# Input weights in contiguous chunks, output weights cast on ScalarE, and new places in the engines' lists, for a fused attention and retention block on eight cores

### Which function is being tuned?

```python
D_MODEL, BATCH, SEQ, DEPTH = 1024, 16, 4096, 1
SPLIT_SIZES = [512, 512, 512, 512, 8, 512, 512, 512, 512]   # fq fk fv fz ff rq rk rv rz; D_IN = 4104
def reference(x, pre_norm_gain, w_in, fox_forget_bias, w_out, post_norm_gain):
    u = rms_norm(x, pre_norm_gain[0])
    proj = jnp.einsum('bsd,de->bse', u, w_in[0])
    fq, fk, fv, fz, ff, rq, rk, rv, rz = jnp.split(proj, split_points, axis=-1)
    # logit[t,s] = q_t.k_s/sqrt(64) + c[t] - c[s], c = cumsum(log_sigmoid(ff + bias)); causal softmax over 4096
    fox = forgetting_attention(fq, fk, fv, ff + fox_forget_bias[0]) * silu(fz)
    # rotary q, k; per chunk of 64: (q k^T * decay) v + q state; state = decay * state + k^T v; group norm
    ret = retention(rq, rk, rv) * silu(rz)
    out = jnp.einsum('bse,ed->bsd', jnp.concatenate([fox, ret], -1), w_out[0])
    return x + rms_norm(out, post_norm_gain[0])
```

### What does the change do?

The host cuts the four pieces of the input matrix out and stacks them as `w_ch`, 4096 rows of 1024 columns, so that a chunk of 128 rows is one contiguous block of 512 KB; before, a chunk was 128 parts of 4,096 bytes, one from each row of 16,416 bytes. The eight output chunks are cast by ScalarE, with a semaphore of its own. The modelled landing of the chunks, by which loads and casts are placed in the lists, goes from 12 + 1.9 j to 28 + 2.4 j, and the start of TensorE's modelled clock from 12.5 to 27. Thirteen lags of the table are new, listed here by their old and new values: ev 0.1 to 0.05, fke 0.1 to 1.3, fqe 0.1 to 0.7, qsw2 1.2 to 1.8, rt 3.0 to 3.3, xm 5.3 to 5.6, xl 7.4 to 8.6, x3 14.0 to 12.8, sd 0.1 to 0.7, og 1.2 to 0.9, om 1.0 to 2.2, xr 6.21 to 6.81, ogate 5.0 to 5.6.

```diff
--- before.py
+++ after.py
@@ -32,7 +32,7 @@
 
 
 
-LAG = {"ev": 0.1, "ea": 0.1, "qsw": 0.2, "ffa": 0.1, "lf": 2.0, "cume": 0.05, "cumv": 1.5, "fke": 0.1, "fqe": 0.1, "qsw2": 1.2, "fve": 0.1, "fzt": 0.05, "fzg": 1.8, "rke": 0.7, "rkp": 2.7, "rqe": 0.1, "rqp": 1.5, "rt": 3.0, "kdp": 2.8, "cs": 1.8, "rve": 0.65, "rzt": 0.05, "rzg": 1.2, "xt": 0.1, "xs": 4.4, "xm": 5.3, "xn": 6.5, "xl": 7.4, "x3": 14.0, "sd": 0.1, "gn1": 0.4, "gn2": 4.0, "sta": 0.7, "stc": 1.5, "osq": 0.05, "og": 1.2, "om": 1.0, "of": 2.8, "ys": 4.7, "xr": 6.21, "mt": 0.2, "ep": 0.3, "fzgate": 2.2, "ogate": 5.0}
+LAG = {"ev": 0.05, "ea": 0.1, "qsw": 0.2, "ffa": 0.1, "lf": 2.0, "cume": 0.05, "cumv": 1.5, "fke": 1.3, "fqe": 0.7, "qsw2": 1.8, "fve": 0.1, "fzt": 0.05, "fzg": 1.8, "rke": 0.7, "rkp": 2.7, "rqe": 0.1, "rqp": 1.5, "rt": 3.3, "kdp": 2.8, "cs": 1.8, "rve": 0.65, "rzt": 0.05, "rzg": 1.2, "xt": 0.1, "xs": 4.4, "xm": 5.6, "xn": 6.5, "xl": 8.6, "x3": 12.8, "sd": 0.7, "gn1": 0.4, "gn2": 4.0, "sta": 0.7, "stc": 1.5, "osq": 0.05, "og": 0.9, "om": 2.2, "of": 2.8, "ys": 4.7, "xr": 6.81, "mt": 0.2, "ep": 0.3, "fzgate": 2.2, "ogate": 5.6}
 
 
 def make_consts(seq_len):
@@ -335,7 +335,7 @@
     landed = []
     chunks = [(piece, kc) for piece in PIECES for kc in range(1 if piece == "ff" else 8)]
     for j, (piece, kc) in enumerate(chunks):
-        landed.append(12 + 1.9 * j)
+        landed.append(28 + 2.4 * j)
         arrival[piece] = landed[j]
         at(landed[j], "wc", piece, kc)
         at((0.1, 0.2, 0.3, 4.1, 5.4, 6.7)[j] if j < N_SLOT else landed[j - N_SLOT] + 1.2, "wl", piece, kc)
@@ -347,7 +347,7 @@
     at(51.5, "xn", 4)
     at(52.5, "xl", 5)
     at(53, "xr", 0)
-    clock[0] = 12.5
+    clock[0] = 27.0
     for gi in range(-1, nq + 1):
         if gi == nq:
             g0 = 4 * gi - 4
@@ -382,7 +382,7 @@
     NG = NSEQ * NT
     NQS = NT // 4
     x_d = nc.dram_tensor("x", [NTOK, D_MODEL], F32, kind="ExternalInput").ap()
-    win_d = nc.dram_tensor("w_in", [D_MODEL, D_IN], F32, kind="ExternalInput").ap()
+    wch_d = nc.dram_tensor("w_ch", [4 * D_MODEL, 1024], F32, kind="ExternalInput").ap()
     wout_d = nc.dram_tensor("w_out", [D_MODEL, D_MODEL], F32, kind="ExternalInput").ap()
     g2_d = nc.dram_tensor("g2", [1, D_MODEL], F32, kind="ExternalInput").ap()
     wff_d = nc.dram_tensor("w_ff", [128, 64], F32, kind="ExternalInput").ap()
@@ -417,6 +417,7 @@
     for piece in PIECES:
         for kc in range(1 if piece == "ff" else 8):
             CHUNK[(piece, kc)] = len(CHUNK)
+    N_IN = CHUNK[("o", 0)]
     CAST_AFTER = {}
     for (piece, kc), j in CHUNK.items():
         CAST_AFTER[piece] = j + 1
@@ -496,7 +497,7 @@
         xpd, mpd = sem("xpd"), sem("mpd")
         d_xl = [sem(f"d_xl{k}") for k in range(4)]
         c_w = [sem(f"c_w{k}") for k in range(N_SLOT)]
-        castd = sem("castd")
+        castd, casto = sem("castd"), sem("casto")
         d_x0 = [sem(f"d_x0_{k}") for k in range(4)]
         d_x, d_xr, d_y, d_cs, d_rt = sem("d_x"), sem("d_xr"), sem("d_y"), sem("d_cs"), sem("d_rt")
         d_u = [sem(f"d_u{k}") for k in range(4)]
@@ -535,6 +536,13 @@
             if g == 1:
                 return xd[:, :]
             return gfox[:, 2 * (g - 2):2 * (g - 1), :].rearrange("p a b -> p (a b)")
+
+        def cast(e, j):
+
+            if j < N_IN:
+                e.wait_ge(castd, j + 1)
+            else:
+                e.wait_ge(casto, j - N_IN + 1)
 
         def xd_of(g):
 
@@ -737,7 +745,7 @@
                 elif s[0] == "o":
                     g, half, j = s[1], s[2], s[3]
                     if g == 0 and j == 0 and half == 0:
-                        e.wait_ge(castd, CAST_AFTER["o"])
+                        cast(e, len(CHUNK) - 1)
                     if j == 0 and half == 0:
                         e.wait_ge(d_mt[g % 2], 16 * (g // 2 + 1))
                     proj("o", (g, half), j, bank("o", g, half)[:, :], lambda kc: mixT[:, g % 2, kc, :],
@@ -831,14 +839,19 @@
                     kc = s[2]
                     j = CHUNK[(piece, kc)]
                     if j >= N_SLOT:
-                        e.wait_ge(castd, j - N_SLOT + 1)
+                        cast(e, j - N_SLOT)
                     if piece == "ff":
                         e.dma_start(out=slot(j, 64), in_=wff_d[:, :]).then_inc(c_w[j % N_SLOT], 16)
                     elif piece == "o":
                         e.dma_start(out=slot(j), in_=wout_d[kc * 128:(kc + 1) * 128, :]).then_inc(c_w[j % N_SLOT], 16)
                     else:
-                        e.dma_start(out=slot(j), in_=win_d[kc * 128:(kc + 1) * 128, SRC[piece]:SRC[piece] + 1024]
-                                    ).then_inc(c_w[j % N_SLOT], 16)
+                        r0 = (j - 1) * 128
+                        e.dma_start(out=slot(j), in_=wch_d[r0:r0 + 128, :]).then_inc(c_w[j % N_SLOT], 16)
+                elif s[0] == "wc" and s[1] == "o":
+                    kc = s[2]
+                    j = CHUNK[("o", kc)]
+                    e.wait_ge(c_w[j % N_SLOT], 16 * (j // N_SLOT + 1))
+                    e.activation(out=WO[:, kc, :], in_=slot(j), func=AF.Copy, scale=0.5).then_inc(casto, 1)
                 elif s[0] == "xe" and s[1] % 2 == 0:
                     g = s[1]
                     e.wait_ge(xpd, g + 1)
@@ -876,7 +889,8 @@
                     p = bank("cum", gi)
                     full(e, "cum", gi)
                     if gi == 2:
-                        e.wait_ge(castd, len(CHUNK))
+                        cast(e, N_IN - 1)
+                        cast(e, len(CHUNK) - 1)
                     if q == 0 and gi > 0:
                         e.wait_ge(pvd, FIRST[(gi - 1, 7)] + 2)
                     if gi > 1:
@@ -952,7 +966,7 @@
         def _(e):
             e.memset(nones[:, :], -1.0).then_inc(set_n, 1)
             for s in ORDER:
-                if s[0] == "wc":
+                if s[0] == "wc" and s[1] != "o":
                     piece = s[1]
                     if piece == "ff":
                         e.wait_ge(c_pack, 16)
@@ -962,9 +976,6 @@
                     if piece == "ff":
                         e.tensor_tensor(out=W[:, :, FF:FF + 8], in0=slot(j, 64).rearrange("p (a b) -> p a b", a=8),
                                         in1=ap(pack, 140, 156, [1, 8], [0, 8]), op=ALU.mult).then_inc(castd, 1)
-                    elif piece == "o":
-                        e.tensor_scalar(out=WO[:, kc, :], in0=slot(j), scalar1=0.5, scalar2=None,
-                                        op0=ALU.mult).then_inc(castd, 1)
                     else:
                         c0 = PIECE_DST[piece]
                         if piece == "fqk":
@@ -1265,7 +1276,7 @@
     gain = np.asarray(pre_norm_gain, np.float32)[0].reshape(8, 128).T
     bias = np.broadcast_to(np.asarray(fox_forget_bias, np.float32)[0].reshape(1, FOX_HEADS), (128, FOX_HEADS))
     shared = dict(
-        w_in=win,
+        w_ch=np.ascontiguousarray(np.concatenate([win[:, SRC[p]:SRC[p] + 1024] for p in PIECES[1:5]], axis=0)),
         w_ff=np.ascontiguousarray(win[:, SRC["ff"]:SRC["ff"] + 8].reshape(8, 128, 8).transpose(1, 0, 2).reshape(128, 64)),
         pack=np.ascontiguousarray(np.concatenate([consts.pop("triu"), consts.pop("small"), gain, bias], axis=1)),
         w_out=np.ascontiguousarray(np.asarray(w_out, np.float32)[0]),
```

### What did one profiled run look like?

One profiled execution on the slowest core, in us unless ns is written; L12 is line 12 of the kernel. 1 busy time (PEld: TensorE's weight loads), 2 busy tenths in 40 slices (PEclk: granted clock), 3 DMA queues, 4 the chain that ended last, 5 costly groups with the idle time before them and its releaser, 6 DMA issues.

```text
span 2217.5 us, 57407 instructions; the slowest of 8 cores (2204.9 to 2217.5 us)
## 1 busy us (share of the span) xinstructions
PE 2008.8 (91%) x18752; PEld 999.2 (45%) x18752; DVE 1130.5 (51%) x2986; ACT 1496.4 (67%) x1958; POOL 595.6 (27%) x839
## 2 busy tenths in 40 slices
PE   3578898999999999999998989899999999999997
PEld 2234454545454454444443535454545445444443
DVE  2473746475554644534426564647555464453344
ACT  1133455676777878989973445567677787897995
POOL 0132414141321402302304241414132140230221
PEclk9789999999999999999999999999999999999999
DMA  8952525242332413313314252525233231320212
GB/s 189 203 136 57 126 66 125 59 121 63 90 89 58 102 41 82 89 25 84 83 27 130 78 121 61 120 60 127 62 90 89 68 92 44 83 75 16 65 43 78
DMA packets 248174, 189.24 MB, mean 85 GB/s; under 512 B 201296, under 2 KB 217936, under 8 KB 247888
## 3 DMA queue, kind: packets, MB, share of 16 engines
q1 hardware_dynamic: 241984, 164.56, 29.6%
q10 hardware_dynamic: 5904, 21.01, 4.6%
HBM read 95.34 MB, written 33.55 MB: 58 GB/s over the span
## 4 chain that ended last, share of the span: by engine, by line
PE 67%; DMA 9%; issue 8%; DVE 7%; ACT 5%; POOL 3%; DVEq 0%; SPq 0%; POOLq 0%; ACTq 0%
PE pb L653 32%; PE sc L787 12%; PE O L821 12%; PE pb L720 5%; ACT PT L944 4%; DMA VA<-w_in 3%; PE sc L798 2%; DMA xd<-x 1%; DMA RT<-rot 1%; DMA y<-xd 1%; DVE mm L1074 1%; DMA uT<-xn 1%; DMA gfox<-x 1%; DVE mixed L1173 1%; DVE mm L1072 1%
## 5 line engine op out<-in xcount | busy, mean ns | idle before, releaser
L944 ACT ACTIVATE PT<-sc,B 128x1024 bf16<-128x1024 f32 x896 | 972.9, 1114 | 221.2 <-PE O L821 114.5
L653 PE MATMUL pb<-W,uT 128*128 128x512 bf16 x3072 | 804.5, 386 | 75.9 <-DVE mm L1074 43.0
L821 PE MATMUL O<-VA,PT 128*128 128x65 bf16 x8448 | 429.5, 195 | 23.6 <-ACT PT L944 12.0
L821 PEld LDWEIGHTS O<-VA,PT 128*128 128x128 bf16 x8448 | 338.2, 98 | 222.2 <-issue 176.2
L787 PE MATMUL sc<-QS,K 64*128 64x512 bf16 (+1 forms) x1152 | 405.0, 374 | 29.5 <-ACT PT L944 25.5
L789 PE MATMUL sc<-QSW,K 64*128 64x512 bf16 (+1 forms) x1152 | 406.6, 375 | 0.0
L653 PEld LDWEIGHTS pb<-W,uT 128*128 128x128 bf16 x3072 | 257.3, 99 | 329.6 <-issue 138.0
L1197 POOL TENSOR_TENSOR rot<-mm 128x256 bf16<-128x256 f32 x128 | 93.6, 731 | 1021.4 <-DVE mm L1074 1021.4
L653 PE MATMUL pb<-WO,mixT 128*128 128x512 bf16 x1024 | 265.1, 381 | 3.9 <-DVE mm L1074 3.5
L787 PEld LDWEIGHTS sc<-QS,K 64*128 64x128 bf16 x1152 | 95.1, 93 | 370.0 <-issue 360.3
L947 ACT ACTIVATE PT<-sc 128x1024 bf16<-128x1024 f32 x128 | 131.1, 1025 | 108.3 <-PE sc L798 90.0
(11 more groups left out here) (103 smaller groups left out, 2199.4 us busy)
## 6 DMA issues: line engine op xcount, KB each, us to landing
x_s<-x SPq DMA_DIRECT2D x62, 512.0 KB, 3.7
xd<-x SPq DMA_DIRECT2D x62, 512.0 KB, 3.9
y<-xd SPq DMA_DIRECT2D x61, 512.0 KB, 2.7
VA<-w_in ACTq DMA_DIRECT2D x32, 512.0 KB, 15.6
QSW<-QS SPq DMA_DIRECT2D x128, 64.0 KB, 2.0
cst<-cossin SPq DMA_DIRECT2D x64, 96.0 KB, 2.0
VA<-w_out ACTq DMA_DIRECT2D x8, 512.0 KB, 9.6
gfox<-x SPq DMA_DIRECT2D x4, 512.0 KB, 11.5
```

The costliest lines, as they stand in the source:

```text
L653: ins = e.matmul(out, lhsT=lhsT(kc), rhs=rhs(kc), start=(kc == 0), stop=(kc == 7))
L821: ins = e.matmul(O[:, c0:c0 + 65], lhsT=PT[:, n % 2, b * 512 + t * 128:b * 512 + (t + 1) * 128], rhs=VA[:, 2 * k + b, h, :], start=(begin ...
L944: e.activation(out=PT[:, n % 2, :], in_=sc[n % 2][:, :], func=AF.Exp, scale=0.125, bias=B[:, k, h:h + 1]).then_inc(expd, 1)
```

### How fast was the old version?

| | |
|---|---|
| median of 3 executions | 2223.15 us (2221.38 to 2329.8) |
| the profiled execution, its own time | 2219.06 us |
| its span, slowest core (cores 2204.9 to 2217.5) | 2217.5 us |
| TensorE busy | 2008.8 us (91%) |
| VectorE, ScalarE, GpSimd busy | 51%, 67%, 27% |
| granted clock of TensorE, mean of a core | 0.975 to 0.981 |
| chain that ended last | PE 67%, DMA 9%, issue 8%, DVE 7%, ACT 5% |
| one cast of a chunk of 1024 columns on VectorE | 0.75 us |
| the casts of the eighth, sixteenth, twenty-fourth and thirty-second chunk of 512 KB (the last of the pieces fqk, fvz, rqk, rvz) begin | 41.97, 64.51, 88.49 and 114.84 us |

### Did it help?

Faster: a run takes 2.5% less time than it did.

The changed kernel takes 2168.99 us (median; 2223.04 us before). The ratio is 0.9751, with a 95% interval of 0.9718 to 0.9783, which is 55 us less (48 to 63). In some executions of nearly every kernel the cores of one die, or of both, showed a lower granted clock and took longer; the medians given here include these executions, while the ratios, and the two times given for the last experiment, leave them out.

The account below looks back on a forecast made before the run. The prediction took the input weights' loads to bound the start and TensorE, 91% busy, the rest after 130 us. From 2223 us it took 27 for waits for casts and 3 for output casts, lags 0: 2193 us, range 2168 to 2224.

Parts of the forecast that it names:

- What bounds the start: First 115 us: input weights load at only 158 GB/s with DMA engines always busy; 300 to 335 GB/s is possible.
- by 80: Start: about 27 chunks still to come at 31.5 us need 42 to 47 us, so would be there by 80 us.
- What the faster loads are worth: Start: of TensorE's 41.6 us of waits for casts of weights, 27 us go.
- the sum: Whole kernel: 2223 - 27 (waits for casts) - 3 (output casts) = 2193 us, with 0 for the lags.
- the stride: Input weight loads: chunks in flight always ask for the same quarter of every 16,416-byte row, taken as why they are slow.
- The lags: given 0: Every group: later evictions can shift TensorE's 46.5 us wait for rotary products either way; 0, with 10 us of spread.
- The feared effect: Every group: key and query evictions 1.2 and 0.6 us later hold up the three banks, 38 us; kernel at 2256 us.
- The output casts on ScalarE: Behind the start: eight casts of 0.75 us leave busy VectorE for ScalarE, which has room; 3 us less.
- The range: Whole kernel: 2168 to 2224 us; faster by over 2% 0.22, within 2% 0.73, slower by over 2% 0.05.

Follow-up runs that it names:

- the last experiment: Kernel before with 1,024 unread rows of zeros ahead of the input matrix, rows still 16,416 bytes: 2217.08 and 2223.9 us, against 2221.7 us for the kernel before.

### Why was the prediction right in its direction and wrong in its size?

**The main cause.** Somewhat over half of the gain comes from faster loads of the input weights at the start, about a third from the new lags. With the layout changed alone the kernel took 35 us less (ratio 0.9842, 95% interval 0.9823 to 0.9862), with the lags changed alone 24 us less (0.9891, 0.9864 to 0.9918), and with the whole change 55 us less (0.9751, 0.9718 to 0.9783). Taken out of the whole change, the layout costs 26 us and the lags 16 us, each uncertain by 9 to 10 us as worked out from the intervals. The profiles put the two gains at two places: on the mean of eight cores the layout alone opens the second of the 16 groups of tiles 28.6 us earlier and changes what follows by 1.0, and the lags alone open it 2.9 us earlier and shorten what follows by 20.9. The two do not add up fully; how much of that is spread between executions and how much interaction isn't settled.

**What bounds the start: right.** The prediction said that the weights' loads set the pace of the first 115 us, with the DMA engines always busy at 158 GB/s, and that they can go at 300 to 335. With the layout alone, core 3 reads 319 GB/s from 45 to 60 us and 335 from 68 to 80 us, and the casts of the input pieces are over at 78.7 us, where "by 80" was forecast. The figure of 335 GB/s itself was read from a stretch, 110 to 120 us, that the prediction took for output weights; input weights were landing in it too, until about 115 us (292 GB/s from 110 to 116 us on core 3, 399 from 116 to 120). In the changed kernel the casts are over only at 88 us, since they stand later in VectorE's list; the second group opens all the same 4 us earlier than with the layout alone (167.4 against 171.3 us, means of eight cores).

**What the faster loads are worth: a term too small.** The prediction took 27 us of TensorE's 41.6 us of waits for casts. With the layout alone these waits fell on core 3 to 16.6 us, by 25, so the mechanism and the size of this step held. But the kernel took 35 us less, and what the sum left out lies in the main ahead of the first cast of a 512 KB chunk: it counted only the 27 chunks that come behind 31.5 us. The tiles of x, whose normalisation everything waits for, share the DMA engines with the first six chunks; with faster reads of those the first loads of tiles of x into `x_s` took 9.6 us in the median instead of 13.2 (core 3, first 40 us), and the first cast began at 25.8 us instead of 31.8. These 25 and 6 us make 31; the last 4 us were not located, and 31 is the lower end of the interval. A transfer that gets out of the way sooner also speeds those that share the engines with it.

**Why they are faster: wrong.** The prediction took the stride for the reason, as it makes all parts of a chunk fall on the same quarter of each row. With rows of exactly 16,384 bytes, where they fall on the same quarter still more strictly, the loads ran at 330 GB/s from 68 to 80 us on core 0, instead of 162, and the kernel gained about as much (ratio 0.9856). Rows of 20,480, 4,352 and 4,128 bytes were fast as well (329, 336 and 325 GB/s), and rows of 16,416 bytes, moved into the second half of a tensor of twice the size, slow again (172). So wide gaps are harmless with parts that begin on a multiple of 4,096, and beginnings that move on by 32 bytes are harmless without wide gaps; what was slow had both. Which rule of the memory that follows isn't shown, and rows of 16,384 bytes plus 256 or more weren't tried. That the layout helped although its reason was wrong is luck: all five other distances that were measured are fast. Nor is the slow one slow all the time: in the kernel before, the input weights moved 297 GB/s on core 0 from 40 to 44 us, and 166 from 45 to 60; what makes the difference isn't shown.

The Trainium skill has a rule on rows that lie far apart ("DMA: Bandwidth & Descriptors", section "Latency and other measured facts"): in copies at row pitches of large powers of two the rate falls, from 207 GB/s at 512 KiB to 103 at 4 MiB, with aliasing of memory channels as an inference, and a pitch padded by 4 KiB or a contiguous tile cures it. This case's traces agree that the pitch alone can halve the rate and that contiguous tiles are fast, but the power of two is not the slow pitch here: 16,384 bytes is fast at 330 GB/s, and that pitch with 32 bytes more, at 162 GB/s, is slow. The same page, section "How a descriptor splits into AXI transactions", says that a read that doesn't begin on a multiple of 256 bytes fetches from the boundary below. By that account a part of 4,096 bytes takes 17 transactions instead of 16, an estimate of some 6%. The measured rates agree that this is small: 325 GB/s with such beginnings and 336 with beginnings on multiples of 256.

**The lags: given 0, worth 16 to 24 us.** This is the step that failed in the sum. The prediction saw TensorE wait 46.5 us for the rotary products of VectorE to free a bank, and put the new lags at 0 with a spread of 10 us, as the later evictions could shift it either way. With the lags alone, that wait fell on core 0 from 48.9 to 34.1 us, and the stretch from the opening of the second group to the end from 2013.8 to 1986.3 us, by 27.5. Of these, 15.0 us are idle time of TensorE, about as much as that wait lost. The other 12.5 us are busy time: the same 17,732 recorded matmuls took 1859.0 us instead of 1871.5, and the core's mean granted clock rose from 0.977 to 0.985. Core 0 gained most; the mean of the eight cores is 20.9 us, 13.7 of them idle and 7.2 busy time. TensorE's list is the same in all these kernels, so it has no less to do: what the lags change is which work of VectorE, ScalarE and GpSimd stands ahead of the evictions that free the three banks. The feared effect, later evictions of keys and queries that hold up the banks, for 38 us, didn't come: the wait for banks fell. The likely reason, only argued here, is that a lag below the true time of a product makes the engine stop in front of it, while work that is ready stands behind. Which of the thirteen lags does it wasn't measured.

**The output casts on ScalarE: given 3 us, not shown.** They and the new places of loads and casts together move the time from a ratio of 0.9842 (layout alone) to 0.9825 (the whole change but the lags), 4 us, and from 0.9891 (lags alone) to 0.9867 (the whole change but the layout), 5 us. Both agree with the 3 us of the forecast, and both lie within the intervals. The output casts were not tried by themselves.

**The range.** Its lower end, 2168 us, was missed by under a microsecond, and only because the two errors of the sum, 8 us for the loads and 16 to 24 for the lags, went the same way. The outcome, faster by over 2%, had been given a chance of 0.22.

### What carries over to other kernels?

When one stage waits for its loads with the DMA engines always busy, compare the GB/s of like loads in the same trace: two arrangements of data with the same size of part that run at 158 and 335 GB/s are a gain in sight, whatever the reason is. Then lay the input out in another way on the host and time it, as contiguous chunks or with another distance between the parts: here five of six distances were quick, and a tail of 32 bytes did harm behind 16,384 bytes but not behind 4,096. And a change of the order in in-order lists that touches every group deserves a term of its own with the size of the wait that it can act on, not a zero: a wait of 46.5 us was there to be shortened, and the lags took some 15 us of it. Waits can also cost more than themselves: with TensorE's waits some of its busy time went too, at a slightly higher granted clock (7 of 21 us behind the start, on the mean of the eight cores).

### What did the runs show of the hardware?

- Loads of 128 parts of 4,096 bytes, all eight cores at once, from 68 to 80 us on core 0: 304 GB/s with parts 4,096 bytes apart (335 on core 3), 325 with 4,128, 336 with 4,352, 330 with 16,384, 329 with 20,480; 162 and 172 GB/s with parts 16,416 bytes apart. Parts 16,416 bytes apart have quick phases too: 297 GB/s from 40 to 44 us. The DMA engines are shown 99 to 101% busy in all of them, so their busy share tells nothing of the rate.
- TensorE's granted clock falls to half (1.2 GHz) in stretches where it waits for weights: 0.51 from 60 to 68 us on core 3 before, with the engine busy for 2.48 of 8 us. In the changed kernel the same stretch has it busy for 8.00 us at 1.00, and the mean over the span rose from 0.976 to 0.985 on that core.
- With the new lags alone the same 17,732 recorded matmuls behind the opening of the second group took 1859.0 us on core 0 instead of 1871.5, with the core's mean granted clock at 0.985 instead of 0.977.
